# Order of products over PSUM banks, filler products at two places, and the first loads of a two-block transformer kernel

## The diff under test

In `wide_unit` the two 512-column products of a pair of banks now come first and the two 256-column products after them. In `row_unit` the two token halves, and so the two banks, alternate with every product. TensorE gets filler products of a matrix of ones into an unused bank: 9 at the beginning, 11 after the first two transposed slots, 19 and 5 around the first two slots of the MLP. The first quarter of x is loaded by ScalarE's queue while SyncE's queue starts on the weights; the other quarters come behind their weight chunk. Tile slot 2 is copied out of PSUM ahead of the fourth weight chunk instead of in the loop.

```diff
-            def unit(key, w, col, before=None):
+            def unit(key, w, col, behind=None):
                 for j in range(n):
-                    if before:
-                        before(j)
                     load(c0 + j, w[j * KC * P:(j + 1) * KC * P, col:col + UNIT], UNIT, KC)
+                    if behind:
+                        behind(j)
...
-                if j < 4:
-                    for t in range(T):
-                        sp.dma_start(xres[:, t, j * UNIT:(j + 1) * UNIT],
-                                     x[t * P:(t + 1) * P, j * UNIT:(j + 1) * UNIT]).then_inc(ld_x[j], 16)
+                if 1 <= j < 4:
+                    c = slice(j * UNIT, (j + 1) * UNIT)
+                    sp.dma_start(xres[:, :, c], x[:, c].rearrange("(t p) d -> p t d", p=P)).then_inc(ld_x[j], 32)
...
                         for f in (2 * pair, 2 * pair + 1):
                             wh = w_hi[:, s, kk * UNIT + f * P:kk * UNIT + (f + 1) * P]
-                            wl = w_lo[:, s, kk * UNIT + f * P:kk * UNIT + (f + 1) * P]
                             pe.matmul(bank(key, f), wh, a[:, tiles[k], :, :].rearrange("p i s -> p (i s)"),
                                       start=k == 0, stop=False, skip_group_check=True)
+                        for f in (2 * pair, 2 * pair + 1):
+                            wl = w_lo[:, s, kk * UNIT + f * P:kk * UNIT + (f + 1) * P]
                             ins = pe.matmul(bank(key, f)[:, 0:S], wl, a[:, tiles[k], 0, :], start=False,
                                             stop=k == chunks * KC - 1, skip_group_check=True)
...
                         for t in range(T):
-                            ah = a[:, tiles[k], 0, t * P:(t + 1) * P]
-                            al = a[:, tiles[k], 1, t * P:(t + 1) * P]
-                            o = bank(key, t)
-                            pe.matmul(o, ah, wh, start=k == 0, stop=False)
-                            pe.matmul(o, ah, wl, start=False, stop=False)
-                            ins = pe.matmul(o, al, wh, start=False, stop=k == chunks * KC - 1)
+                            pe.matmul(bank(key, t), a[:, tiles[k], 0, tokens[t]], wh, start=k == 0, stop=False)
+                        for t in range(T):
+                            pe.matmul(bank(key, t), a[:, tiles[k], 0, tokens[t]], wl, start=False, stop=False)
+                        for t in range(T):
+                            ins = pe.matmul(bank(key, t), a[:, tiles[k], 1, tokens[t]], wh, start=False,
+                                            stop=k == chunks * KC - 1)
...
+            def keep_warm(n):
+                for _ in range(n):
+                    pe.matmul(pa[:, 3, 0:P], ones[:, :], ones[:, :], start=True, stop=True)
...
+            pe.wait_ge(consts_set, 1)
+            keep_warm(9)
             pe.wait_ge(ld_ident, 16)
...
                     for kp in range(2):
                         turn(("x", 0), kp, x_tiles, kp, 4)
+                    keep_warm(11)
                 have_turned(("x", l), 0)
...
+            keep_warm(19)
             for kp in range(2):
                 mlp_turn(kp)
+            keep_warm(5)
             have_turned("mlp", 0)
...
+            act.dma_start(xres[:, :, 0:UNIT], x[:, 0:UNIT].rearrange("(t p) d -> p t d", p=P)).then_inc(ld_x[0], 32)
...
             turn_hi(("x", 0), 1, 1, g_col)
-            for c in range(2, RING):
-                round_chunk(c)
+            round_chunk(2)
+            turn_hi(("x", 0), 2, 2, g_col)
+            round_chunk(3)
...
-                    if l == 0 and j + 2 < UC:
-                        turn_hi(("x", 0), j + 2, (j + 2) % 4, g_col)
+                    if l == 0 and j + 3 < UC:
+                        turn_hi(("x", 0), j + 3, (j + 3) % 4, g_col)
```

More of the change, by code:

```diff
@@ L512, in row_unit @@
                         wh, wl = w_hi[:, s, kk * UNIT:(kk + 1) * UNIT], w_lo[:, s, kk * UNIT:(kk + 1) * UNIT]
+                        tokens = [slice(t * P, (t + 1) * P) for t in range(T)]
                         for t in range(T):
-                            ah = a[:, tiles[k], 0, t * P:(t + 1) * P]
-                            al = a[:, tiles[k], 1, t * P:(t + 1) * P]
-                            o = bank(key, t)
-                            pe.matmul(o, ah, wh, start=k == 0, stop=False)
-                            pe.matmul(o, ah, wl, start=False, stop=False)
-                            ins = pe.matmul(o, al, wh, start=False, stop=k == chunks * KC - 1)
+                            pe.matmul(bank(key, t), a[:, tiles[k], 0, tokens[t]], wh, start=k == 0, stop=False)
[4 more added lines that the diff above has]
+                                            stop=k == chunks * KC - 1)
                     ins.then_inc(used, 1)
@@ L588, in pe_program @@
             y_tiles = [tmp[:, t, :] for t in range(T)]
+            pe.wait_ge(consts_set, 1)
+            keep_warm(9)
             pe.wait_ge(ld_ident, 16)
-            pe.wait_ge(consts_set, 1)
             for l in range(DEPTH):
@@ L1620, in dve_program @@
             turn_lo(("x", 0), 1, 1, g_col)
-            for c in range(2, RING):
-                split_chunk(c)
+            split_chunk(2)
+            turn_lo(("x", 0), 2, 2, g_col)
+            split_chunk(3)
             for l in range(DEPTH):
@@ L1629, in qk_hook @@
                 def qk_hook(j):
-                    if l == 0 and j + 2 < UC:
-                        turn_lo(("x", 0), j + 2, (j + 2) % 4, g_col)
+                    if l == 0 and j + 3 < UC:
+                        turn_lo(("x", 0), j + 3, (j + 3) % 4, g_col)
                     if l == 0 and 1 <= j < 5:
```

## The program it belongs to

```python
def first_block(x, ...):
    for l in range(2):
        h = _rms_norm(x, norm_g[l])
        proj = jnp.einsum('bsd,de->bse', h, w_in[l])          # 2048 x 6208
        ...                                                   
        x = x + jnp.einsum('bse,ed->bsd', mixed, w_out[l])    # 2048 x 2048
    return _rms_norm(x, final_norm_g)

def squared_relu_mlp(u, w_up, w_down):
    hdn = jax.nn.relu(jnp.einsum('bsd,df->bsf', u, w_up))     # 2048 x 8192
    return jnp.einsum('bsf,fd->bsd', hdn * hdn, w_down)       # 8192 x 2048

def second_block(h, ...):
    mix = hybrid_mixer(rmsnorm(h, ...), ...)                  # w_in_2, w_out_2
    h = h + rmsnorm(mix, norm_mix_post)
    ff = squared_relu_mlp(rmsnorm(h, norm_mlp_pre), w_up, w_down)
    return h + rmsnorm(ff, norm_mlp_post)
```

## The kernel as it stood

| what | value |
|---|---|
| median of three runs | 2430.6 us |
| profiled execution, and its span | 2430.03 us, 2428.5 us |
| TensorE busy | 2397.0 us (99%) |
| VectorE, ScalarE busy | 1519.7 us (63%), 1169.2 us (48%) |
| products of row units, L517 to L519 | 1840 each |
| products of wide units, L496 and L498 | 2048 each |
| idle TensorE, waits of over 1 us | 8.0 us (for x), 3.0 us (first copies of tiles), 4.4 us (ahead of the MLP) |
| from start to start of a pair L496, L498 | 0.64 us from 12.96 to 18.0 us and from 1700.3 to 1704.9 us, 0.353 us elsewhere |
| granted TensorE clock, 1700.3 to 1704.7 us; 1705.6 to 1709 us | 0.50; 1.00 |
| from start to start in column units, 256 columns | 0.120 us |
| fp32 products of 128 columns (two passes), start to start of a product | 0.22 us |

### Profiler output for the unedited kernel

How to read it: one execution, slowest core, us unless ns; L and a number is a source line. 1 busy time by engine, 2 the same in 40 slices (tenths; PEclk the granted TensorE clock), 3 DMA queues, 4 the chain that set the end, 5 groups by cost and what they waited for, 6 DMA issues and landing times.

```text
span 2428.5 us, 32551 instructions
## 1 busy us (share of the span) xinstructions
PE 2397.0 (99%) x13026; PEld 2062.5 (85%) x13026; DVE 1519.7 (63%) x2237; ACT 1169.2 (48%) x1722; POOL 69.8 (3%) x93
## 2 busy tenths in 40 slices
PE   8999999999999999999999999999999999999997
PEld 6888888888888888888889999887888888888886
DVE  5555776655567666554556778765765665666657
ACT  4444564544456454444444446854544444444443
POOL 0000000000000000000000002310000000000000
PEclk9999999999999999999999999999999999999999
DMA  8666554666655466666555666555566666665664
GB/s 261 201 196 182 156 154 133 178 189 192 192 155 149 141 188 183 191 190 192 164 147 157 179 181 185 176 184 184 167 199 189 190 191 191 190 190 184 194 190 136
DMA packets 254354, 436.67 MB, mean 180 GB/s; under 512 B 28387, under 2 KB 53475, under 8 KB 253692
## 3 DMA queue, kind: packets, MB, share of 16 engines
q1 hardware_dynamic: 250080, 420.86, 58.3%
q0 software_dynamic: 2288, 10.94, 1.3%
q10 hardware_dynamic: 1836, 2.80, 0.3%
HBM read 432.40 MB, written 4.24 MB: 180 GB/s over the span
## 4 chain that ended last, share of the span: by engine, by line
PE 96%; DVE 2%; ACT 1%; DMA 1%; issue 0%; SPq 0%; POOL 0%; ACTq 0%; DVEq 0%
PE ps L496 19%; PE ps L517 17%; PE ps L519 17%; PE ps L518 17%; PE ps L498 10%; PE ps L473 3%; PE ps L475 3%; PE ps L474 3%; PE ps L548 1%; PE ps L566 1%; DMA raw<-in_w_in 1%; PE ps L653 0%; PE ps L654 0%; PE ps L574 0%; ACT w_hi L1009 0%
## 5 line engine op out<-in xcount | busy, mean ns | idle before, releaser
L1491 DVE TENSOR_TENSOR w_lo<-raw,w_hi 128x1024 fp32r<-128x1024 f32 (+1 forms) x801 | 978.2, 1223 | 836.9 <-ACT w_hi L1009 836.3
L1009 ACT CAST w_hi<-raw 128x1024 fp32r<-128x1024 f32 (+1 forms) x801 | 835.9, 1046 | 1045.6 <-PE ps L519 510.6
L517 PE MATMUL ps<-w_hi,a 128*128 128x512 f32 x1840 | 732.8, 398 | 0.0
L496 PE MATMUL ps<-a,w_hi 128*128 128x512 f32 x2048 | 726.3, 399 | 4.4 <-DVE a L1546 4.2
L519 PE MATMUL ps<-w_hi,a 128*128 128x512 f32 x1840 | 717.7, 390 | 0.0
L518 PE MATMUL ps<-w_lo,a 128*128 128x512 f32 x1840 | 716.7, 390 | 0.0
L498 PE MATMUL ps<-a,w_lo 128*128 128x256 f32 x2048 | 576.0, 281 | 0.0
L496 PEld LDWEIGHTS ps<-a,w_hi 128*128 128x128 f32 x2048 | 386.3, 189 | 98.5 <-DVE a L1546 5.8
L519 PEld LDWEIGHTS ps<-w_hi,a 128*128 128x128 f32 x1840 | 345.3, 188 | 73.7
L517 PEld LDWEIGHTS ps<-w_hi,a 128*128 128x128 f32 x1840 | 345.7, 188 | 72.9 <-issue 4.0
L518 PEld LDWEIGHTS ps<-w_lo,a 128*128 128x128 f32 x1840 | 345.9, 188 | 68.4
(11 more groups left out here) (217 smaller groups left out, 1397.3 us busy)
## 6 DMA issues: line engine op xcount, KB each, us to landing
raw<-in_w_in SPq DMA_DIRECT2D x384, 512.0 KB
raw<-in_w_out SPq DMA_DIRECT2D x128, 512.0 KB
raw<-in_w_up SPq DMA_DIRECT2D x128, 512.0 KB
raw<-in_w_down SPq DMA_DIRECT2D x128, 512.0 KB
raw<-in_w_ukv SPq DMA_DIRECT2D x32, 256.0 KB
raw<-in_w_uq SPq DMA_DIRECT2D x24, 256.0 KB
arena<-sums_scratch POOLq DMA_DIRECT2D x16, 256.0 KB, 4.3
arena<-in_rows_c POOLq DMA_DIRECT2D x3, 1024.0 KB, 5.9
```

Source lines behind the costliest of these rows:

```text
L496: pe.matmul(bank(key, f), wh, a[:, tiles[k], :, :].rearrange("p i s -> p (i s)"), start=k == 0, stop=False, skip_group_check=True)
L517: pe.matmul(o, ah, wh, start=k == 0, stop=False)
L1009: act.copy(w_hi[:, s, 0:size[c]], raw[:, s, 0:size[c]]).then_inc(rounded, 1)
L1491: dve.tensor_tensor(w_lo[:, s, 0:size[c]], raw[:, s, 0:size[c]], w_hi[:, s, 0:size[c]].bitcast(F32), ALU.subtract).then_inc(split, 1)
```

## Measured

Change in run time: -0.49%.

The changed kernel takes 2418.4 us (median of five runs, 2418.23 to 2419.95) against 2430.6 us before: ratio 0.9951, 95% interval 0.994 to 0.9962, or 12.2 us less. The span of the profiled execution fell from 2428.5 to 2416.9 us, by 11.6 us.

What follows compares the result with a forecast made beforehand. The prediction took TensorE to bound the kernel (2397.0 of 2428.5 us busy) and summed 7 (wide units) + 2.4 (start of the MLP) + 2.6 (beginning) = 12 us, so 2418.6 us, range 2410 to 2427.

Steps and rivals of the forecast that it cites:

- the wide units: Wide units: the new order halves the changes of length, saving 0.007 us in each two pairs, 1024 times, 7 us.
- the beginning: Kernel start: 2.3 us from eight pairs at 0.64, about 0.9 from an earlier first chunk, minus 0.6 for fillers; 2.6 taken.
- the start of the MLP: Ahead of the MLP: fillers in the idle 4.42 us give 2.1 us, earlier transposes perhaps 0.3; 2.4 in the sum.
- The row units: Row units: the step across a bank change equals that within a bank, 0.23 us, so the reordering gives nothing.
- changes of length: Wide units: switching between 512 and 256 columns costs 0.007 us per pair; halving the switches gives 7 us.
- the repeated bank: Wide units: the alternative source of the 0.007 us per pair; if it is the cause, the new order gives 14 us.
- earlier transposes: Start of the MLP: the eight transposes, 1.90 us at the lower clock, come earlier, for perhaps 0.3 us.
- the clock: Beginning: eight pairs run at 0.64 us after the first pair's start at 12.96 us; 2.3 us to win.
- an earlier first chunk: Beginning: the first weight chunk is issued earlier, for about 0.9 us.
- fillers that run over: Beginning: the eleven fillers may eat 0.6 us of the gain.
- The way to slower that the prediction named: Clock stays low through fillers, delaying first pairs by 1.5 (beginning), 3.6 and 1.4 us (MLP); bank order gives nothing: 2437 us; slower 0.05.

## Looking back

### Why the prediction was right in its sum and wrong in its terms

The forecast was 2418.6 us, and 2418.4 was measured. That they agree within 0.2 us is luck. Two of the three terms of the sum were mis-sized, and the errors cancelled: the wide units were put at 7 us and gave 4.6, the beginning at 2.6 and gave 4.9, the start of the MLP at 2.4 and gave 2.1.

**The main cause.** The medians differ by 12.2 us and the profiled spans by 11.6, and these come from three places. At the beginning, 4.9 us: TensorE starts on the weights 1.8 us earlier, runs them at 2.4 GHz, and no longer waits for the third slot of tiles, which is now copied earlier. At the start of the MLP, 2.1 us: fillers keep the clock at 2.4 GHz through the wait for the norm. In the wide units, 4.6 us net: the new order runs in all of them at one pace (0.3483 us a pair, outside the starts and pauses), where the old one ran at 0.3533 in some and at 0.3467 in others. With the old order of products put back, the kernel took 2424.16 us; without fillers, 2422.14; with the slot copied late again, 2423.39. These losses, with the 2.4 us of the loads below, add up to 16.9 us, more than 12.2, so the parts are not independent of each other.

**The row units: right.** The step across a bank change was seen to be as long as the one within a bank, so alternating banks were given nothing. The step is 0.227 us with either order.

**The wide units: wrong on what costs.** The prediction took 0.353 us as the pace of all pairs and put the excess of 0.007 us over the pace of the single products down to changes of length or to the repeated bank. It was read from one stretch of the MLP, and the table of the profile before gives it for all pairs outside the two slow stretches. In the QK units of the second block, in three of the four of layer 1 and in the second up projection the same order ran at 0.3467 us a pair, with the same changes of length and the same repeats; in the second block the new order lost 0.82 us. The repeated bank is out as a cause: with the short products in the reversed order of banks, so that half of the steps stay in one bank, the kernel took 2418.84 us and the pairs 0.3483; and with banks and lengths both alternating, the first QK unit of layer 1 still ran at 0.3533. Nor does the order alone fix the pace: in the kernel before with only the copy of the third slot moved, the QK units of layer 1 took 92.0 us instead of 90.77, at 0.3533 instead of 0.3467. What sets which pace an alternating sequence falls into stays open; the new order has shown only one in every trace with it.

**The start of the MLP: right but for 0.3 us.** The prediction let fillers keep the clock up while TensorE waits for the norm, for 2.1 us, and added 0.3 for earlier transposes. The mechanism held, and 2.1 us were measured. The first pair doesn't start sooner after the last product of the unit before (7.42 us before, about 7.3 after, the latter by the starts 1687.84, plus 0.23 for the second of its two products, and 1695.36), so the 0.3 us for earlier transposes didn't appear as such. With the fillers taken out, the granted clock was 0.50 (1.2 GHz) from 1694.6 to 1701.3 us, behind TensorE's idle time, and the first up projection 1.8 us longer. The Trainium skill, "TensorE: Matmul & The Clock Gate", section "Part 1: The HAM clock gate", says that "the default state is throttled, and activity releases the throttle"; these traces agree, with 0.50 behind the idle stretch without fillers and 1.00 with them.

**The beginning: mis-sized.** 2.6 us were forecast, and 4.9 measured. The prediction added 2.3 us for the clock and 0.9 for an earlier first chunk and subtracted 0.6 for fillers that run over; the slot copied earlier had no term. The first pair started 1.83 us sooner, not 0.9, and the fillers didn't run over (TensorE is idle for 1.84 us behind them). The clock gave less: without fillers the first QK unit took 28.51 us instead of 26.78, so 1.7. Before, it took 29.85; the remaining 1.3 us belong to the slot, the new order and a shorter start at the slow pace, which these traces don't tell apart.

What had no term is an interlock: the copy of the third slot stood behind the roundings of the fourth and the fifth weight chunk, whose landing it had nothing to do with. In the kernel before, TensorE's products waited 0.19 us for it. A gain ahead of it is partly given back there: with the new loads alone the first pair started at 10.85 us, 2.1 us sooner, TensorE then waited 1.91 us for the slot, and at the second QK unit 1.6 us were left. With everything but the slot, the wait was 1.81 us, the granted clock was 0.50 behind it, and the kernel took 5.0 us more than the changed one. Not all of that is shown to be the slot's: in the profile a first stretch at 0.50 (11.8 to 15.1 us) lies ahead of the wait. Against the profile with the short products' banks reversed, which has the same first stretch, the slot cost 3.6 us. By the start of the second QK unit the slot alone won 0.4 us, the loads alone 1.6, and both with the new order but without fillers 3.4. So the earlier slot is worth more once the work ahead of it is faster.

**What stays open.** The share of the loads in the changed kernel. With the old loads put back the kernel took 2420.85 us, 2.4 us more, but its profiled execution had an early first chunk all the same, and 1.5 us of its time went in a stretch at 1.2 GHz elsewhere.

**The way to slower that the prediction named**, fillers at the lower clock that delay the work behind them, did not come true at either place: they ended before the tiles were ready at the beginning, and ahead of the MLP the pair behind them started as soon after the last unit as before (about 7.3 and 7.42 us).

### What to carry to other kernels

A gain at the head of a pipeline is worth only what the next wait leaves of it. Look for work that stands in an engine's order behind a transfer that it doesn't need, and move it in the same change. Idle stretches of TensorE can cost twice, once in waiting and once at the lower clock; the fillers that ended before the awaited data was there delayed nothing here. Take the pace of a product from several stretches of the trace, not from one, before putting an excess down to its order.

### What the runs showed of the hardware

- One sequence of products has two paces. Alternating products of 512 and 256 columns ran at 0.3467 us a pair in some units and at 0.3533 in others of the same code. Once steady, the pace lasts for whole units. In two kernels that differ only far ahead, the same four units took 90.77 and 92.0 us; whether the edit or the execution decides is not shown.
- A product costs about 13.3 ns on top of its columns at 2.4 GHz: 226.7 ns for 512 columns (213.3 for the columns alone) and 120 ns for 256 (106.7). The Trainium skill, "TensorE: Matmul & The Clock Gate", section "Wait — 56ns, not 53.3ns?", states about 2.5 ns for warm matmuls one after the other. For these products, each with a weight load of its own, the measurement decides: 13.3 ns.
- Fillers did not hold the clock in every execution: with the short products' banks reversed the granted clock was 0.53 from 11.8 to 15.1 us, behind the wait that follows the fillers, though that wait is as long as in the changed kernel (1.83 and 1.84 us). That execution took 2419.47 us, and two others of the same kernel 2418.12 and 2418.21.
- Idle TensorE of 1.8 us was followed by a stretch at 1.2 GHz in some executions and not in others: with the slot copied late the granted clock was 0.50 from 22.1 to 25.4 us, behind 1.81 us of idle time; with the new loads alone 1.91 us at the same place were followed by pairs of 0.35 us.
